# A decoder layer with forgetting attention on eight cores: the pivot taken from x's first chunk, sigmoid written with tanh, and some steps placed anew

## The edit

- **Opening.** x's first MB is loaded as two DMAs of 512 KB; PE's pivot products wait for the first alone, no longer for the small loads. They signal one by one; ACT scales the first half of the mean, DVE the second. ACT's first instruction is a Square of ones into r8, which has no reader. ACT's cast of `flw`, its low half on DVE, the bias steps and `pick` on DVE move behind the subtractions. ACT's first weight split (`open_split(0)`) moves ahead of the square root, DVE's (`open_low(0)`) ahead of the first modulation. PE spreads r directly behind the mean, ahead of `ada(0)`; `row_copy(0)` moves behind r's copy. SP issues `w_start` 0 ahead of ada tile 0.
- **Sigmoid.** ACT applies tanh(x/2); the DVE instruction behind it computes (tanh + 1) times the product. For the g jobs and the merged result this gives twice the value; the factor 4 that comes together is taken out of the residual gate (`GATE_SCALE`) in ACT's copy of it. The Exps without a reader are gone.
- **Places.** `v_out(1)` stands behind the first own chunk of unit K 2 3 instead of behind its last; forget steps 27 to 29 one to two places later; `m_turn` 0 and 1 one item earlier.

```diff
-             ((17, 18, 19, 20), (21,)), ((22, 23), (24,), (25,), (26,), (27,), (28, 29)))
+             ((17, 18, 19, 20), (21,)), ((22, 23), (24,), (25,), (26,), (), (27,)))
...
-        if c == UNIT_PIECES - 1:
-            late = late + ([("v_out", 1)] if (kind, head) == ("K", 2) else [("v_out", head)] if kind == "V" and head > 1 else [])
-        put(unit, *[("fg", i) for i in (steps[0] if steps else ())])
+        if (kind, head, c) == ("K", 2, 3):
+            early = early + [("v_out", 1)]
+        if c == UNIT_PIECES - 1 and kind == "V" and head > 1:
+            late = late + [("v_out", head)]
+        steps_now = steps[0] if steps else (28, 29) if unit == ("K", 2, 0) else ()
+        put(unit, *[("fg", i) for i in steps_now])
...
-              ("yf", 1, 6): [("p_v", 7)], ("yf", 2, 3): [("fox_turn", 2)], ("yf", 3, 4): [("m_turn", 0)],
-              ("yf", 3, 7): [("m_turn", 1)], ("out", 0, 3): [("m_turn", 2)], ("out", 0, 7): [("m_turn", 3)],
+              ("yf", 1, 6): [("p_v", 7)], ("yf", 2, 3): [("fox_turn", 2)], ("yf", 3, 3): [("m_turn", 0)],
+              ("yf", 3, 6): [("m_turn", 1)], ("out", 0, 3): [("m_turn", 2)], ("out", 0, 7): [("m_turn", 3)],
...
-                for n in range(KD // 2):
+                sp.dma_start(x_raw[:, 0, :], x_turned[0]).then_inc(L["x_first"], 16)
+                sp.dma_start(x_raw[:, 1, :], x_turned[1]).then_inc(x_loaded[0], 16)
+                for n in range(1, KD // 2):
                     sp.dma_start(x_raw[:, 2 * n:2 * n + 2, :], x_turned[2 * n:2 * n + 2].rearrange("k p t -> p k t")
                                  ).then_inc(x_loaded[n], 16)
+                load_start(0)
                 load_ada(0)
-                load_start(0)
...
-                act.wait_ge(L["flw"], 16)
-                act.wait_ge(S["flw_ready"], 1)
-                nc.scalar.copy(flw_r[:, :, 0:FOX_HEADS], flw[:]).then_inc(S["flw_split"], 1)
+                act.wait_ge(S["ones_ready"], 1)
+                nc.scalar.activation(r8[:], ones[:, 0:8], ACT.Square)
                 act.wait_ge(S["pivot_summed"], 1)
-                nc.scalar.activation(stat_b[:], U[:, 2:4, :].rearrange("p a t -> p (a t)"), ACT.Copy, scale=1.0 / P
-                                     ).then_inc(S["pivot_ready"], 1)
+                nc.scalar.activation(stat_b[:, 0:HALF], U[:, 2, :], ACT.Copy, scale=1.0 / P).then_inc(S["pivot_ready"], 1)
...
-                    nc.scalar.activation(var8[:], std8[:], ACT.Exp)
...
-                        nc.scalar.activation(dst, W0[:], ACT.Sigmoid).then_inc(S["own_sig"], 1)
+                        nc.scalar.activation(dst, W0[:], ACT.Tanh, scale=0.5).then_inc(S["own_sig"], 1)
...
-                    nc.scalar.copy(stage_slot(("gate_out", cg)), T[:]).then_inc(S["gate_read"], 1)
+                    nc.scalar.activation(stage_slot(("gate_out", cg)), T[:], ACT.Copy, scale=1.0 / GATE_SCALE).then_inc(S["gate_read"], 1)
...
+                nc.vector.memset(flw_r[:].bitcast(F32), 0.0).then_inc(S["flw_ready"], 1)
+                dve.wait_ge(S["pivot_summed"], 2)
+                ts(stat_b[:, HALF:], U[:, 3, :], 1.0 / P, None, ALU.mult).then_inc(S["pivot_ready"], 1)
+                dve.wait_ge(S["pivot_ready"], 2)
+                for k in range(KD):
+                    if k:
+                        dve.wait_ge(x_loaded[k // 2], 16)
+                    tt(x_raw[:, k, :], x_raw[:, k, :], stat_b[:], ALU.subtract).then_inc(S["pivoted"], 1)
...
-                        tt(dst, W0[:], dst, ALU.mult).then_inc(S["own_read"], 1)
+                        stt(out=dst, in0=dst, scalar=1.0, in1=W0[:], op0=ALU.add, op1=ALU.mult).then_inc(S["own_read"], 1)
...
-                        tt(merged[:, n, :], y, m_gate[n], ALU.mult).then_inc(S["y_read"], 1)
+                        stt(out=merged[:, n, :], in0=m_gate[n], scalar=1.0, in1=y, op0=ALU.add, op1=ALU.mult).then_inc(S["y_read"], 1)
...
-                pe.wait_ge(L["small"], 80)
-                pe.wait_ge(x_loaded[0], 16)
+                pe.wait_ge(L["x_first"], 16)
                 for a in range(2):
-                    last = mm(U[:, 2 + a, :], ones[:], x_raw[:, 0, a * HALF:(a + 1) * HALF], start=True, stop=True)
-                last.then_inc(S["pivot_summed"], 1)
+                    mm(U[:, 2 + a, :], ones[:], x_raw[:, 0, a * HALF:(a + 1) * HALF], start=True, stop=True
+                       ).then_inc(S["pivot_summed"], 1)
...
                 spread(mean8, 2).then_inc(S["mean_spread"], 1)
+                pe.wait_ge(S["r_small"], 1)
+                spread(r8, 0).then_inc(S["r_spread"], 1)
+                pe.wait_ge(L["small"], 80)
                 ada(0)
-                pe.wait_ge(S["r_small"], 1)
-                last = spread(r8, 0)
-                last.then_inc(S["r_spread"], 1)
                 row_fold(0)
```

More of the change, by code:

```diff
@@ L455, in build @@
         st_out = [sem(f"staged_out_{i}") for i in range(2)]
-        L = {n: sem("loaded_" + n) for n in ("small", "flw", "valid", "sq", "sk", "sv", "gs", "x", "gate",
+        L = {n: sem("loaded_" + n) for n in ("small", "x_first", "flw", "valid", "sq", "sk", "sv", "gs", "x", "gate",
                                              "gate_bias", "lng", "lnb")}
@@ L657, in _ @@
                 nc.scalar.copy(mean_part, U[:, 0, :]).then_inc(S["part_copied"], 1)
+                act.wait_ge(L["flw"], 16)
+                act.wait_ge(S["flw_ready"], 1)
+                nc.scalar.copy(flw_r[:, :, 0:FOX_HEADS], flw[:]).then_inc(S["flw_split"], 1)
+                open_split(0)
                 act.wait_ge(S["var_ready"], 1)
@@ L774, in own_out @@
                     if job[0] == "g":
-                        nc.scalar.activation(dst, W0[:], ACT.Sigmoid).then_inc(S["own_sig"], 1)
+                        nc.scalar.activation(dst, W0[:], ACT.Tanh, scale=0.5).then_inc(S["own_sig"], 1)
                     elif job[0] == "m":
-                        nc.scalar.activation(dst, W0[:], ACT.Sigmoid).then_inc(S["own_read"], 1)
+                        nc.scalar.activation(dst, W0[:], ACT.Tanh, scale=0.5).then_inc(S["own_read"], 1)
                     else:
@@ L946, in _ @@
                    ).then_inc(S["flw_low"], 1)
-                own(nc.vector.memset(pick[:].bitcast(F32), 0.0))
-                dve.wait_ge(S["ident_ready"], 1)
-                for part in range(3):
-                    rows = slice(32 * part, 32 * part + FOX_HEADS)
-                    last = nc.vector.tensor_copy(pick[rows, :], ident[rows, 32 * part:32 * part + FOX_HEADS])
-                last.then_inc(S["pick_ready"], 1)
-                dve.wait_ge(S["pivot_ready"], 1)
-                for k in range(KD):
-                    dve.wait_ge(x_loaded[k // 2], 16)
-                    tt(x_raw[:, k, :], x_raw[:, k, :], stat_b[:], ALU.subtract).then_inc(S["pivoted"], 1)
-                dve.wait_ge(S["sq_summed"], KD)
-                nc.vector.tensor_copy(sq_part, U[:, 1, :]).then_inc(S["part_copied"], 1)
                 dve.wait_ge(S["var_summed"], 1)
@@ L995, in open_low @@
                     tt(open_lo[n % 2], raw, open_hi[n % 2].bitcast(F32), ALU.subtract).then_inc(S["start_lo"], 1)
+                own(nc.vector.memset(pick[:].bitcast(F32), 0.0))
+                dve.wait_ge(S["ident_ready"], 1)
+                for part in range(3):
+                    rows = slice(32 * part, 32 * part + FOX_HEADS)
+                    last = nc.vector.tensor_copy(pick[rows, :], ident[rows, 32 * part:32 * part + FOX_HEADS])
+                last.then_inc(S["pick_ready"], 1)
                 dve.wait_ge(S["mean_ready"], 1)
```

11 lines of the change are left out of this document (6 added, 5 removed).

## The computation

```python
ada = c @ w_ada[l] + b_ada[l]
shift, scale, gate = jnp.split(ada, 3, axis=-1)
h = _layer_norm(x) * (1.0 + scale[:, None, :]) + shift[:, None, :]
proj = h @ w_in[l]
(fq, fk, fv, flog, sq, sk, sv, g_fox, g_swa, m_fox, m_swa) = jnp.split(proj, SPLIT_IDX, axis=-1)
o_fox = _forgetting_attention(...)       # 8 heads of 128, causal, with a cumulated forget gate
o_swa = _sliding_window_attention(...)   # 16 query heads of 64, 4 key heads, window 128, sinks, ALiBi
y_fox = (o_fox * jax.nn.silu(g_fox)) @ w_br_fox[l]
y_swa = (o_swa * jax.nn.silu(g_swa)) @ w_br_swa[l]
merged = jax.nn.sigmoid(m_fox) * y_fox + jax.nn.sigmoid(m_swa) * y_swa
sub = merged @ w_out[l]
z = DEEPNORM_ALPHA * x + gate[:, None, :] * sub
x = _layer_norm(z) * ln_g[l] + ln_b[l]
```

## The kernel as it stood

| what | value |
|---|---|
| runs of the kernel | 891.73, 913.78 and 962.12 us, median 913.78 |
| the profiled execution, its own time | 890.54 us |
| its span, slowest core (core 3) | 888.6 us; the eight cores 877.4 to 888.6 |
| PE busy | 824.0 us (93%) |
| DVE busy | 555.3 us (62%) |
| ACT busy | 427.0 us (48%) |
| DMA | 195.56 MB, mean 220 GB/s |
| the chain that ended last | PE 75%, DMA 8%, DVE 7%, ACT 4%, issue 4% |

### One profiled run, no edit

How to read it: one execution, slowest core, us unless ns; L and a number is a source line. 1 busy time by engine, 2 the same in 40 slices (tenths; PEclk the granted TensorE clock), 3 DMA queues, 4 the chain that set the end, 5 groups by cost and what they waited for, 6 DMA issues and landing times.

```text
span 888.6 us, 14057 instructions; the slowest of 8 cores (877.4 to 888.6 us)
## 1 busy us (share of the span) xinstructions
PE 824.0 (93%) x4204; PEld 638.8 (72%) x4204; DVE 555.3 (62%) x862; ACT 427.0 (48%) x721; POOL 9.6 (1%) x30
## 2 busy tenths in 40 slices
PE   1989999998998999999999999999999999999893
PEld 0466666676787987786877777877787778777772
DVE  1756565476553465675666756665576556578997
ACT  1722222334553355544445645545545556467762
POOL 1000000000000000000000000000000000000000
PEclk9989999999998999999999999999999999999998
DMA  8999977444554547665667676766576655999991
GB/s 267 332 333 328 314 241 226 114 126 143 166 150 147 155 147 233 190 223 187 215 184 243 197 227 202 233 190 212 178 257 203 192 173 182 310 336 306 332 353 58
DMA packets 52192, 195.56 MB, mean 220 GB/s; under 512 B 6156, under 2 KB 8844, under 8 KB 49816
## 3 DMA queue, kind: packets, MB, share of 16 engines
q1 hardware_dynamic: 43360, 181.42, 64.7%
q10 hardware_dynamic: 8760, 13.25, 4.5%
HBM read 188.88 MB, written 5.77 MB: 219 GB/s over the span
## 4 chain that ended last, share of the span: by engine, by line
PE 75%; DMA 8%; DVE 7%; ACT 4%; issue 4%; ACTq 1%; DVEq 0%; SPq 0%
PE units L1307 34%; PE own_bank L1296 7%; PE own_bank L1298 6%; PE own_bank L1297 6%; DMA w_raw<-w_main 4%; PE turn_bank L1321 3%; DMA late_f<-w_main 3%; DVE w_lo L935 2%; PE units L1344 2%; ACT w_hi L621 2%; PE own_bank L1307 2%; PE score_banks L1291 1%; DMA prev_far<-key_valid 1%; PE score_banks L1307 1%; PE units L1296 1%
## 5 line engine op out<-in xcount | busy, mean ns | idle before, releaser
L935 DVE TENSOR_TENSOR w_lo<-w_raw,w_hi 128x512 fp32r<-128x512 f32 x341 | 227.1, 689 | 177.7 <-ACT w_hi L621 176.1
L621 ACT CAST w_hi<-w_raw 128x512 fp32r<-128x512 f32 x341 | 203.0, 620 | 207.8 <-PE units L1307 95.2
L1307 PE MATMUL units<-h_hi,w_hi 128*128 128x512 f32 x480 | 157.6, 410 | 7.7 <-ACT scratch L719 3.3
L1307 PE MATMUL units<-h_lo,w_hi 128*128 128x512 f32 x480 | 152.8, 400 | 0.0
L1307 PE MATMUL units<-h_hi,w_lo 128*128 128x512 f32 x480 | 152.8, 400 | 0.0
L1296 PE MATMUL own_bank<-w_hi,h_hi 128*128 128x512 f32 (+1 forms) x288 | 115.5, 401 | 13.3 <-DVE w_lo L935 12.8
L1298 PE MATMUL own_bank<-w_hi,h_lo 128*128 128x512 f32 (+1 forms) x288 | 111.6, 387 | 0.0
L1297 PE MATMUL own_bank<-w_lo,h_hi 128*128 128x512 f32 (+1 forms) x288 | 111.5, 387 | 0.0
L1307 PEld LDWEIGHTS units<-h_hi,w_hi 128*128 128x128 f32 x480 | 87.8, 192 | 27.6 <-issue 10.1
L1307 PEld LDWEIGHTS units<-h_lo,w_hi 128*128 128x128 f32 x480 | 91.5, 191 | 22.4
L1307 PEld LDWEIGHTS units<-h_hi,w_lo 128*128 128x128 f32 x480 | 91.3, 190 | 22.4
(11 more groups left out here) (291 smaller groups left out, 1081.4 us busy)
## 6 DMA issues: line engine op xcount, KB each, us to landing
w_raw<-w_main SPq DMA_DIRECT2D x211, 512.0 KB, 4.6
late_f<-w_main SPq DMA_DIRECT2D x47, 512.0 KB, 17.0
ada_ring<-w_ada_tiles SPq DMA_DIRECT2D x11, 2048.0 KB, 16.6
ada_more<-w_ada_tiles SPq DMA_DIRECT2D x5, 2048.0 KB, 18.8
x_raw<-x_turned SPq DMA_DIRECT2D x8, 1024.0 KB, 17.3
staged<-staging ACTq DMA_DIRECT2D x18, 256.0 KB, 3.9
w_raw<-w_start SPq DMA_DIRECT2D x8, 384.0 KB, 19.8
swa_raw<-staged ACTq DMA_DIRECT2D x16, 128.0 KB, 5.4
```

Of the source, the lines that this page charges most:

```text
L621: nc.scalar.copy(slot_hi[w_slot(w)], raw).then_inc(S["piece_hi"], 1)
L935: tt(slot_lo[w_slot(w)], raw, slot_hi[w_slot(w)].bitcast(F32), ALU.subtract).then_inc(S["piece_lo"], 1)
L1307: last = mm(banks[a], w, h[:, k, halves[a]], start=(k == 0 and part == 0), stop=(stop and part == 2))
```

## Measured

Change in run time: -0.69%.

| | kernel before | changed kernel |
|---|---|---|
| median of the runs taken side by side | 892.53 us | 886.25 us |
| profiled execution, its own time | 890.54 us | 881.64 us |
| its span by core | 877.4 to 888.6 us | 871.8 to 879.4 us |

The ratio is 0.9931, with a 95% interval from 0.9902 to 0.996: faster by 0.7%, which is within the 2% that the chances spoke of, as forecast. A second comparison of the same two kernels gave 0.9909 (0.9884 to 0.9934), 880.97 against 888.32 us. The median of 913.78 us shown ahead of the change came from three executions of which two were disturbed.

The account below looks back on a forecast made before the run. Bounds: the opening by its late start, x's landing close behind; the middle by PE; the tail by the weight stream. Terms -4.6 - 2.8 - 1.4 - 1.1 = -9.9 us against 890.54 gave 880.6 us, range 869 to 892.

Parts of the forecast that it names:

- less: Rival: opening pays half as x lands later, V's copy brings new waits, loads give 0; -4.3, 886.2 us; chance 0.18.
- The pivot (-4.6): Opening: PE waits for x's first 512 KB alone; last subtraction ends at 34.1 instead of 38.74; -4.6 us, bounds -10 and -2.
- sign of being wrong: Opening: the last x load landing after 33 was listed as showing the forecast wrong.
- Slower than before: PE at its lower clock: Rival, opening: PE at its lower clock cannot keep up with the sums; +6.0 there, 892.6 us; chance 0.04.
- The order behind the sums (0): After x's sums: r spread directly behind the means, ada(0) after it; same PE work; 0, bounds -1 and +1.
- V (-2.8, and -1.4 for the clock): V's second head: earlier copy removes a 3.3 us PE wait, -2.8 us; half the next unit's clock loss goes, -1.4.
- Tanh (-1.1): Attention and gates: 18 table loads go, nearly all in ACT's idle time; -1.1 us, bounds 0 and -3.
- One is bare: Of the table loads, only that at the third sliding-window scores, begun at 584.58, was taken to delay work.
- The wait at the third scores: Third sliding-window scores: PE's 2.15 us wait for a weight split, until 589.59, was to fall under 1.2 us.
- under 1 us in all: Gate: twelve three-operand DVE instructions, 749 ns against 0.65 us each, add under 1 us beside PE; cost 0.
- The turns (0): Tail: m_turn 0 and 1 earlier remove a 2.9 us wait, but last weights land as before; 0, bounds -2.9 and 0.
- the two reasons given: Tail, why the turns gain 0: DVE does the same work without a pause; the weight stream is full.

Follow-up runs that it names:

- the single trial: One part alone on the kernel before: V's earlier copy, ratio 0.9959, -3.7 us; in the Tanh paragraph, sigmoid by Tanh without the unread Exps, 0.9989, -1.0 us.
- the turns' trial: Kernel before with only m_turn 0 and 1 one item earlier: ratio 0.9993 (0.9972 to 1.0015), -0.6 us.

## Looking back

### Why the prediction was right, and where not

**The total.** Forecast 880.6 us, -9.9 against the profiled execution. The profiled executions differ by 8.9 us, the comparisons by 6.2 and 8.1 (ratios 0.9931 and 0.9909). 886.25 us lies inside the range, and by the number nearest to the rival "less" (886.2). Parts of that rival's mechanism did happen: x's last load landed up to 1 us later than the 31.6 taken, and the small steps behind the sums lost the clock on seven cores where four had lost it before. The rest didn't: V's copy gave nearly its full term, and the opening more than -2.3. The second comparison's median, 880.97 us, is so near the forecast by luck: its kernel before took 888.32 us, 2.2 less than the execution forecast against.

**The pivot (-4.6).** Right in kind: x's last load sets the end. At the fold of the sums the gain in the mean of the cores was -3.8 us in the changed kernel's first profile, -4.6 in the second and -4.6 with the opening alone; at the first units it was -3.6, -4.2 and -3.6. Two things came between. First, the landing: the prediction took 31.6 from core 3, which was one of the earliest; the mean of the cores before was 32.7 (31.6 to 35.7), and in the changed kernel's two profiles 32.7 and 31.9. On core 6 the load landed at 33.5 (8.23 + 25.29), past the 33 that the prediction named as a sign of being wrong, and the last subtraction ended at 36.0, not 34.1. Second, the 0.2 to 1.0 us lost behind the fold, which is the clock's (below). On core 3 itself the first units moved from 57.11 to 52.93, so there the term was nearly met.

**Slower than before: PE at its lower clock.** It did not occur: the sums ran at a granted clock of 1.00 from 26 to 34, although PE was busy for 3.18 and 2.31 of 4 us and waited for each pair (the windows' first two rows):

```profile
26.00:30.00 4.00, 3.18 (x24) 0.65 (x16) 2.43 (x3) 2.86 (x3) 0.00 (x0) 1.00 1.03 306
30.00:34.00 4.00, 2.31 (x16) 0.60 (x16) 2.67 (x3) 2.11 (x2) 0.00 (x0) 1.00 1.07 280
42.00:46.00 4.00, 4.00 (x24) 4.00 (x23) 2.08 (x9) 1.01 (x1) 0.00 (x0) 0.57 1.04 347
```

In the small steps at 42 to 46 the clock was 0.57, as it had been low in such a stretch before (0.50).

**The order behind the sums (0).** Right: at a granted clock of 1.00 the stretch took 13.44 us on four cores before and 13.44 and 13.47 on the one such core in each profile of the changed kernel. What the means lost there is the clock, which fell on four cores before and on seven of eight in both profiles after.

**V (-2.8, and -1.4 for the clock).** Right in both: PE's waits from own 40 to 60 fell by 2.5 us and the stretch by 3.8 in the mean of the cores, so 1.3 us were clock, near the half of 2.8 us that the prediction took without a row for the half. The time of the single trial, -3.7, agrees.

**Tanh (-1.1).** The single trial's -1.0 us is at the forecast, but its interval holds nothing as well, so that is no confirmation. The reading was incomplete. "One is bare" was wrong: the last head's scores had a second bare load, in the tail, where ACT of core 3 before went from a split into the load and on to the Exp:

```profile
797.06 0.62 ACT L621 CAST w_hi<-w_raw 128x512 fp32r<-128x512 f32 x1 [2.77 <-PE units L1298]
797.70 1.28 ACT L734 ACT_TABLE_LOAD   x1
...
799.11 1.10 ACT L736 ACTIVATE scratch<-score_banks,neg_max 128x1024 f32<-128x1024 f32 x1
```

PE's waits fell by 0.7 to 1.0 us there. The wait at the third scores, forecast at under 1.2 us, was 0.8 to 1.2 on five cores and 1.6 to 2.0 on three in the first profile, and at most 0.9 on all eight in the second. Where it was 2.00 (core 6), the load was gone, but PE ran out of weights while ACT still waited for DVE's maxima. The new DVE form cost nothing: 677 to 682 ns for each of the four in the tail's sums, 682 to 685 for the old one; the prediction's "under 1 us in all" would have been 1.2 by its own rows (12 times 0.10).

**The turns (0).** Right: the wait is gone, and the same 2 us return 8 us later. Of the two reasons given, the traces bear out the first, that DVE does the same work: it had no pause over 0.2 us on any core of the trial. No engine waited for the weight stream in that stretch of the trial, though its DMA share was 1.0.

**What the sum left out.** It had no cost for the waits near 400. The long wait there was 1.7 to 1.9 us before and 2.2 in both profiles of the changed kernel, and the clock fell on more cores. What causes either is open. No part alone made the wait longer than 1.9 us. With the opening alone all eight cores had a lower clock there, with Tanh alone five, with V's copy alone four; but the two turns alone, whose edit lies 400 us later, had none where the kernel before had three, so such counts change with the execution too.

### What to carry to other kernels

When PE's wait is put down to a split, look at what the splitting engine did just before it: a task that itself waits, placed ahead of the splits, costs its wait, its work and sometimes PE's clock, and moving it one or two places on the changed kernel was worth nearly as much here as the whole change (on the kernel before, 2.1 us). Removing hidden work pays little: 18 table loads, 23 us of ACT, gave about 1 us. A load that a wait hides can come into view when that wait goes, so look at both. Take a landing time from all cores, not from the one profiled as slowest.

### Hardware behaviour that was not expected

- Of waits of nearly the same length at the same place, some took PE's clock down to 0.50 and some didn't. In own 120 to 140 before, core 0 had 2.2 us of waits, a granted clock of 0.96 and took 46.3 us; core 5 had 1.7 us, 1.00 and took 43.9. In the turns' trial the eight cores had 1.7 to 2.7 us of waits and none lost the clock; with the opening alone they had 1.9 to 3.3 and all did. So such a gap costs about 2 us by the draw, and comparing single cores across kernels misleads by as much.
- The time from the fold of the sums to the first units, which PE spends in small steps, falls on a few values, and the granted clock tells which: before, 13.4 us on the four cores with 1.00 in the mean of the stretch, 15.0 to 15.1 on the two with 0.89, 16.7 on the two with 0.80. The two profiles of the changed kernel have 13.4 and 13.5 at 1.00, 14.2 to 14.5 at 0.87, 14.9 to 15.1 at 0.89 and 16.5 at 0.79.
- On core 6 of the changed kernel, x's loads were all issued by 9.1 us and the last landed at 33.5; holding back everything behind them left the landing where it was (31.8 in the mean of the cores, against 32.7 and 31.9 in the changed kernel's two profiles).
